# Expert weights loaded in runs of 4 KB, with gather and down projection reordered to match

**Trace summary.** How to read it: one execution, slowest core, us unless ns; L and a number is a source line. 1 busy time by engine, 2 the same in 40 slices (tenths; PEclk the granted TensorE clock), 3 DMA queues, 4 the chain that set the end, 5 groups by cost and what they waited for, 6 DMA issues and landing times.

```text
span 1308.4 us, 18032 instructions
## 1 busy us (share of the span) xinstructions
PE 1274.2 (97%) x5802; PEld 1035.2 (79%) x5802; DVE 977.7 (75%) x1055; ACT 762.1 (58%) x842; POOL 4.8 (0%) x9
## 2 busy tenths in 40 slices
PE   7999999999999999999999999999999999999995
PEld 5788888777867888888888888878887888878883
DVE  4657666667777855555547999899979999799987
ACT  4644444542432444444446777677767777777764
POOL 0000000000000000000000000000000000000000
PEclk9999999999999999999998999999999999999998
DMA  9586555644544566676546999899989999899961
GB/s 316 177 289 185 177 178 176 201 137 151 178 138 138 188 197 193 208 252 220 173 166 245 341 367 385 290 313 377 378 324 316 349 373 373 287 312 384 369 243 66
DMA packets 171637, 331.33 MB, mean 253 GB/s; under 512 B 11612, under 2 KB 12349, under 8 KB 171074
## 3 DMA queue, kind: packets, MB, share of 16 engines
q1 hardware_dynamic: 166368, 321.95, 71.8%
q10 hardware_dynamic: 5218, 8.74, 2.1%
HBM read 328.55 MB, written 2.10 MB: 253 GB/s over the span
## 4 chain that ended last, share of the span: by engine, by line
PE 51%; issue 47%; DVE 1%; ACT 0%; DMA 0%; POOLq 0%; DVEq 0%; POOL 0%; ACTq 0%
PE bank L1158 15%; PE bank L1160 15%; PE bank L1159 15%; PE bank L1278 2%; PE bank L1296 1%; PE bank L1270 1%; PE bank L1235 0%; DVE wide L1139 0%; DMA x_tok<-in_x 0%; PE bank L1257 0%; PE bank L1182 0%; PE bank L1356 0%; PE bank L1333 0%; PE bank L1214 0%; PE bank L1367 0%
## 5 line engine op out<-in xcount | busy, mean ns | idle before, releaser
L663 DVE TENSOR_TENSOR w_lo<-raw,w_hi 128x1024 fp32r<-128x1024 f32 x404 | 490.6, 1223 | 218.0 <-ACT w_hi L361 188.4
L361 ACT ACTIVATE w_hi<-raw 128x1024 fp32r<-128x1024 f32 x212 | 223.5, 1059 | 270.2 <-PE bank L1160 270.2
L1158 PE MATMUL bank<-w_hi,feat_hi 128*128 128x512 f32 x640 | 260.7, 407 | 3.7 <-DVE w_lo L663 3.7
L1160 PE MATMUL bank<-w_hi,feat_lo 128*128 128x512 f32 x640 | 253.4, 396 | 0.0
L1159 PE MATMUL bank<-w_lo,feat_hi 128*128 128x512 f32 x640 | 253.4, 396 | 0.0
L1158 PE MATMUL bank<-w_hi,mid_hi 128*128 128x512 f32 x640 | 251.3, 393 | 0.0
L663 DVE TENSOR_TENSOR w_lo<-raw_more,w_hi 128x1024 fp32r<-128x1024 f32 x192 | 233.1, 1223 | 24.1 <-ACT w_hi L374 11.9
L1160 PE MATMUL bank<-w_hi,mid_lo 128*128 128x512 f32 x640 | 249.7, 390 | 0.0
L1159 PE MATMUL bank<-w_lo,mid_hi 128*128 128x512 f32 x640 | 249.2, 389 | 0.0
L374 ACT ACTIVATE w_hi<-raw_more 128x1024 fp32r<-128x1024 f32 x192 | 202.6, 1062 | 64.4 <-PE bank L1160 64.4
L374 ACT ACTIVATE w_hi<-raw 128x1024 fp32r<-128x1024 f32 x192 | 202.8, 1061 | 53.6 <-PE bank L1160 53.4
(11 more groups left out here) (194 smaller groups left out, 924.4 us busy)
## 6 DMA issues: line engine op xcount, KB each, us to landing
raw<-in_w_in SPq DMA_DIRECT2D x144, 512.0 KB, 4.3
raw<-in_w_gate SPq DMA_DIRECT2D x100, 512.0 KB, 5.1
raw_more<-in_w_up SPq DMA_DIRECT2D x96, 512.0 KB, 4.8
raw<-in_w_down SPq DMA_DIRECT2D x64, 512.0 KB, 5.9
raw_more<-in_w_down SPq DMA_DIRECT2D x64, 512.0 KB, 5.7
raw<-in_w_out SPq DMA_DIRECT2D x32, 512.0 KB, 4.9
raw_more<-in_w_gate SPq DMA_DIRECT2D x32, 512.0 KB, 5.2
raw<-in_w_up SPq DMA_DIRECT2D x32, 512.0 KB, 4.9
```

The lines of the kernel that those rows point to most:

```text
L361: nc.scalar.activation(w_hi[:, u % SPLIT], raw[:, u % RAW], ACT.Copy).then_inc(hi_done, 1)
L663: V.tensor_tensor(w_lo[:, u % SPLIT], slot(u), w_hi[:, u % SPLIT], ALU.subtract).then_inc(lo_done, 1)
L1158: mm(acc[b], hi[:, k, cols], w_hi[:, s, j], start=first, stop=False)
L1160: last = mm(acc[b], lo[:, k, cols], w_hi[:, s, j], start=False, stop=last_k)
```

**Starting point.**

| | before |
|---|---|
| median of 3 runs | 1310.19 us |
| span of the profiled execution | 1308.4 us |
| TensorE matmul busy | 1274.2 us (97%) |
| VectorE busy | 977.7 us (75%) |
| ScalarE busy | 762.1 us (58%) |
| bytes by DMA | 331.33 MB in 171637 packets, mean 253 GB/s |

**Reference program.**

```python
def hier_moe(h, w_rg, b_rg, w_re, b_re, w_gate, w_up, w_down):
    '''Top-1 expert group, then top-2 experts inside it; gated-MLP experts.'''
    ...
    comb = jnp.einsum('bske,bsk->bse', jax.nn.one_hot(eid, N_EXPERTS, dtype=f32), wts).astype(h.dtype)
    act = jax.nn.silu(jnp.einsum('bsd,edf->bsef', h, w_gate)) * jnp.einsum('bsd,edf->bsef', h, w_up)
    return jnp.einsum('bsef,efd->bsd', act * comb[..., None], w_down)
...
    x = x + hier_moe(rms_norm(x, g_ffn[i]), w_rg[i], b_rg[i], w_re[i], b_re[i],
                     w_gate[i], w_up[i], w_down[i])
    return rms_norm(x, g_final)
```

**Change tried.** The rows of the gate and up weights are dealt to the partitions so that a partition of a unit holds two neighbouring rows (p j) instead of two rows 128 apart (j p); each partition then reads one run of 4 KB. The gather matmul takes the columns of the tokens with a step of two, so that the gathered activations have the same order. A unit of the down weights is now 128 rows of 1024 columns, instead of 256 rows of 512. The down projection therefore goes over the four row blocks for banks 4 and 5 first, and then for banks 6 and 7, and the ScalarE copies of these banks wait for units 92, 92, 96 and 96 in place of 90, 92, 94 and 96.

```diff
@@ -303,14 +303,15 @@
                         w = (w_gate if kind == "g" else w_up)[0]
                         for u in range(8):
                             src = w[bass.ds(e, 1), u * UK * P:(u + 1) * UK * P, :].rearrange(
-                                "e (j p) n -> p (e j) n", p=P)
+                                "e (p j) n -> p (e j) n", j=UK)
                             load_m(i8, pos, src)
                             pos += 1
                     else:
-                        for c in range(4):
-                            for u in range(2):
-                                src = w_down[0][bass.ds(e, 1), u * UK * P:(u + 1) * UK * P,
-                                                c * N:(c + 1) * N].rearrange("e (j p) n -> p (e j) n", p=P)
+                        for c in range(2):
+                            for k in range(4):
+                                src = w_down[0][bass.ds(e, 1), k * P:(k + 1) * P,
+                                                c * UK * N:(c + 1) * UK * N].rearrange(
+                                    "e p (j n) -> p (e j) n", j=UK)
                                 load_m(i8, pos, src)
                                 pos += 1
                 return pos
@@ -332,7 +333,7 @@
 
             n8 = more * (12 * GROUPS) + (M8 + 12 * GROUPS)
             for u in range(SPLIT):
-                load_m(n8, u, w_gate[0, 0, u * UK * P:(u + 1) * UK * P, :].rearrange("(j p) n -> p j n", p=P))
+                load_m(n8, u, w_gate[0, 0, u * UK * P:(u + 1) * UK * P, :].rearrange("(p j) n -> p j n", j=UK))
             for b in range(TB):
                 for h in range(D // N):
                     cols = slice(h * N, (h + 1) * N)
@@ -600,7 +601,7 @@
             def group(i8, i):
 
                 def y_evac_here(q):
-                    act.wait_ge(unit_done, 8 * i8 + (90 + 2 * q))
+                    act.wait_ge(unit_done, 8 * i8 + 92 + 4 * (q // 2))
                     y_evac(q)
 
                 def perm_evac():
@@ -1404,9 +1405,10 @@
             def gather(n, q, dst):
 
                 for kk in range(4):
-                    k = 4 * q + kk
+                    u, j = 2 * q + kk // UK, kk % UK
                     for b in range(TB):
-                        last = mm(bank[:, dst, kk * CAP:(kk + 1) * CAP], wide_t[:, b, k * P:(k + 1) * P], perm[:, b],
+                        last = mm(bank[:, dst, kk * CAP:(kk + 1) * CAP],
+                                  wide_t[:, b, u * UK * P + j:(u + 1) * UK * P:UK], perm[:, b],
                                   start=b == 0, stop=b == TB - 1)
                 last.then_inc(S["ga_mm"], 1)
 
@@ -1465,11 +1467,20 @@
                 def down(e):
 
                     pe.wait_ge(S["act_lo_s"], PER * i + e + 1)
-                    for c in range(4):
-                        gemm(i8, DOWN_AT[e] + 2 * c, 2,
-                             (act_hi[:, e % 2].rearrange("p (k s) -> p k s", k=4),
-                              act_lo[:, e % 2].rearrange("p (k s) -> p k s", k=4)),
-                             [bank[:, 4 + c]], hooks, rows=1, start=e == 0, stop=e == PER - 1)
+                    for c in range(2):
+                        for k in range(4):
+                            u = DOWN_AT[e] + 4 * c + k
+                            pe.wait_ge(lo_done, 8 * i8 + u + 1)
+                            hi, lo = (a[:, e % 2, k * P:(k + 1) * P] for a in (act_hi, act_lo))
+                            first, final = e == 0 and k == 0, e == PER - 1 and k == 3
+                            for j in range(UK):
+                                dst = bank[:, 4 + UK * c + j]
+                                mm(dst, hi, w_hi[:, u % SPLIT, j], start=first, stop=False)
+                                mm(dst, hi, w_lo[:, u % SPLIT, j], start=False, stop=False)
+                                last = mm(dst, lo, w_hi[:, u % SPLIT, j], start=False, stop=final)
+                            last.then_inc(unit_done, 1)
+                            for f in hooks.get(u, ()):
+                                f()
 
                 def scatter_last(s):
```

**After the run.** Change in run time: +0.82%.

The changed kernel takes 1321.16 us (median of 4 runs, 1320.1 to 1321.62) beside 1310.17 us for the kernel before. The ratio is 1.0082, 95% interval 1.0068 to 1.0097: slower by 11.0 us.

A forecast was written before the change was run, and what follows sets the result against it. TensorE was taken to bound the expert stage. Three stalls of 1.5 us plus 2.2 us at the end made 6.7 us, cut to 6.3, giving 1316.5 us, range 1312 to 1320.5.

The forecast's parts named there:

- TensorE is the bound, and loads in runs of 4 KB bring 0 us: Expert stage: splits wait for TensorE, not for weight loads, so quicker 512 KB loads only fill slots earlier; counted 0 us.
- Copies which wait hold up the splits behind them: ScalarE and VectorE work in order; last group's first y copy starts at 1281.20, not 1277.58, split 99 ends near 1292.1, not 1289.85.
- The end of the kernel moves by 2.2 us: VectorE's final adds, which start 2.8 us after the split, move by about 2.2 us.
- A stall of 1.5 us at the end of three groups: TensorE needs split 99 about 1.5 us sooner in a group with a successor: a 1.5 us stall, three times.
- The gather with a step of two costs 0 us: Gather matmuls read the same words with a step of two, with matmuls, splits and bytes unchanged; counted 0 us.
- a slower strided read: Possible slower strided weight read in the 160 gather matmuls; would add to the sum, no size given.
- The cut from 6.7 to 6.3 us because the end might hide a little: Kernel end: the summed loss of 6.7 us was lowered to 6.3 us since the end may hide a little.
- Slack between the engines takes the delay up, and the time is 1311.5 us: Rival: four-deep split ring's slack absorbs the delay, leaving the final 2 us or less, 1311.5 us; within 0.2% given 0.12.

**Why the prediction was wrong.**

The main cause of the loss is the position of the waits. TensorE takes the expert weights in units of 512 KB, 96 to an expert group; ScalarE and then VectorE split each unit into a high and a low part, in order of units. Four copies of the down projection's result stand in the same order, ahead of splits that could run sooner, and the new order of the down projection makes these copies wait for later units. With only that wait changed in the kernel before, it takes 1319.4 us in place of 1310.3, which is 9.1 of the 11.0 us. With all of the change, but the copies placed behind later splits, it takes 1313.8 us. The prediction said 1316.5 us, range 1312 to 1320.5; the kernel took 1321.16.

- **TensorE is the bound, and loads in runs of 4 KB bring 0 us: right.** The splits wait for TensorE and not for loads, before and after. With only the down projection changed the time is that of its waits alone (1319.39 and 1319.42 us). With the gate and up loads beside the new gather it is 1312.52 us, where the gather alone gives 1311.49; the two intervals overlap, and a group takes 146.73 and 146.72 us. The Trainium skill, page "DMA: Bandwidth & Descriptors", section "Specifications", puts the smallest transfer for line rate at 512 B or more; by that both 2 KB and 4 KB are beyond it, and the trace agrees in that 30% fewer packets moved the load queue's share only from 71.8% to 70.5%.
- **Copies which wait hold up the splits behind them: right, and the largest term.** ScalarE idles 3.61 us ahead of the first copy. The prediction let the fourth unit of the next group be split about 2.25 us later; with the waits alone changed it is 2.22 us later (14.25 us behind the start of the last gather, 12.03 before).
- **The end of the kernel moves by 2.2 us: right.** From the last gather to the end the kernel takes 2.33 us more, and with the waits alone 2.05 us more (32.63 against 30.58).
- **A stall of 1.5 us at the end of three groups: too small; the step that failed.** The delay was followed only to that split, which is the last before the first scatter matmul (the scatter puts a group's result back to its tokens while the next group runs; VectorE adds it). Up to there the stall measured 1.62 us with the waits alone. But VectorE was still late: the next unit's split held TensorE up for 0.17 us, and the third scatter, which overwrites a bank that VectorE must have added first, began 0.37 us later still. That makes 2.18 us a group, 2.0 us more in all than the 3 x 1.5 counted.
- **The gather with a step of two costs 0 us: wrong; the second step that failed.** A gather is eight matmuls that collect a quarter of the columns of a group's tokens; the new order of the weight rows makes it read them with a step of two. Inside the groups each gather takes 0.09 us more (2.04 in place of 1.95), and a group with four of them 0.35 us more. For all 20 gathers that would be 1.8 us, an estimate: the first four run as one block, whose time moves between 8.78 and 10.05 us in traces of kernels that have the old gather. With the gather alone changed the median rises by 1.15 us and with the new loads beside it by 2.2 us, so the size in the timed runs is known only to about 1 us. The prediction named a slower strided read only as a possibility outside its sum. The Trainium skill, page "SBUF — State Buffer", section "Door 1: The DMA port swizzle", lets float32 be read with a step of up to four for free, as 16 bytes hold four words and two hits a line are enough. By that rule a step of two costs nothing; here it costs 5% of the gather's 1.95 us, so the measurement decides.
- **The cut from 6.7 to 6.3 us because the end might hide a little: wrong.** The end hid nothing that shows: it took 2.05 to 2.33 us where 2.2 were counted.
- **Slack between the engines takes the delay up, and the time is 1311.5 us: this other way did not happen.** Each of the three groups lost 2.18 us with the waits alone.

The terms as measured add up: 3 x 2.18 + 2.05 with the waits alone, and 20 x 0.09 for the gather, are 10.4 us of the 10.7 us between the two spans. The remaining 0.3 us was not pinned down; the stretch before the expert loop alone moves by up to 0.7 us between traces of kernels that are the same there (first scatter at 707.02 before and at 707.73 with only the waits changed).

**What to carry to other kernels.**

When a reordering makes a result complete later, look for every in-order engine that picks it up at a fixed place: the cost is not the later result but the ready work that queues behind the wait, and moving the pick-up behind that work gives most of it back (here 7.4 of 11.0 us, when the four copies were put behind later splits). Follow a delay past the first point where the bound engine catches up, until every engine in the ring is back on its old schedule. Longer runs of a load brought nothing here, where no engine waited for a load, while the layout they asked of the other operand cost 0.35 us in each group.

**What the runs showed of the hardware that was not expected.**

A matmul whose stationary operand (the one loaded into the array as weights, here the tokens) is float32 with a step of two words loads it a little slower: 193 ns in place of 187 at the shortest, 196 in place of 192 in the median, and a group of eight such matmuls takes 2.04 us in place of 1.95. With the gather alone changed, and every load of the kernel as before, the figures are the same. It shows as busy time of TensorE and as no wait, so only a comparison of the same group in two traces finds it.
